# Two transformer stacks on one core: the residual part of the first stack's weight slabs computed on Pool instead of VectorE

**Profiler page.** The page is one execution under the profiler, slowest core; times in us unless marked ns, Lnnn a source line. Parts: engine busy times, 40 slices in busy tenths (PEclk is TensorE's granted clock), DMA queues, the critical chain, the costliest instruction groups (busy, mean ns, idle before and its releaser), DMA issues.

```text
span 4216.0 us, 55438 instructions
## 1 busy us (share of the span) xinstructions
PE 3866.8 (92%) x18900; PEld 3057.5 (73%) x18900; DVE 2212.9 (52%) x3228; ACT 1364.2 (32%) x2053; POOL 114.0 (3%) x381
## 2 busy tenths in 40 slices
PE   7998899999999898999997799889999978988997
PEld 6845777788876376878884677668888856766776
DVE  6563335644655533465446655365353566536445
ACT  5423433222353154332221233324132223324222
POOL 0001100000000010000000000000000000000000
PEclk9999899999999997999998899889999989999998
DMA  3243013222222600232221100111111111012221
GB/s 126 89 155 125 1 70 109 100 99 91 90 100 71 237 13 11 110 110 92 98 97 61 55 26 20 46 41 70 60 60 64 66 56 45 20 68 80 97 92 70
DMA packets 44775, 325.28 MB, mean 77 GB/s; under 512 B 5088, under 2 KB 5216, under 8 KB 6112
## 3 DMA queue, kind: packets, MB, share of 16 engines
q1 hardware_dynamic: 43920, 316.07, 20.6%
q10 hardware_dynamic: 720, 7.40, 0.5%
HBM read 321.36 MB, written 2.10 MB: 77 GB/s over the span
## 4 chain that ended last, share of the span: by engine, by line
PE 78%; DVE 9%; ACT 4%; issue 4%; DMA 3%; DVEq 2%; ACTq 1%; SPq 0%
PE psum L601 11%; PE psum L603 11%; PE psum L602 11%; PE psum L944 9%; PE psum L946 9%; PE psum L945 9%; PE psum L1057 3%; DMA wst<-weights 3%; PE psum L1032 3%; PE psum L803 2%; PE psum L669 2%; PE psum L1043 2%; DVE wlo L1543 2%; PE psum L646 2%; ACT whi L1167 2%
## 5 line engine op out<-in xcount | busy, mean ns | idle before, releaser
L1167 ACT ACTIVATE whi<-wst 128x2048 fp32r<-128x2048 f32 x248 | 473.7, 1910 | 822.0 <-PE psum L946 386.1
L1543 DVE TENSOR_TENSOR wlo<-wst,whi 128x2048 fp32r<-128x2048 f32 x248 | 568.0, 2290 | 209.1 <-ACT whi L1167 207.9
L601 PE MATMUL psum<-xh,whi 128*128 128x512 f32 x1328 | 525.2, 395 | 36.1 <-DVE wlo L1543 16.3
L602 PE MATMUL psum<-xl,whi 128*128 128x512 f32 x1328 | 521.6, 393 | 0.0
L603 PE MATMUL psum<-xh,wlo 128*128 128x512 f32 x1328 | 520.9, 392 | 0.0
L944 PE MATMUL psum<-xh,whi 128*128 128x512 f32 x944 | 380.0, 403 | 53.0 <-DVE xl L1961 41.7
L945 PE MATMUL psum<-xl,whi 128*128 128x512 f32 x944 | 373.4, 396 | 0.0
L946 PE MATMUL psum<-xh,wlo 128*128 128x512 f32 x944 | 373.0, 395 | 0.0
L601 PEld LDWEIGHTS psum<-xh,whi 128*128 128x128 f32 x1328 | 252.4, 190 | 94.6 <-issue 39.7
L603 PEld LDWEIGHTS psum<-xh,wlo 128*128 128x128 f32 x1328 | 252.2, 190 | 53.3
L602 PEld LDWEIGHTS psum<-xl,whi 128*128 128x128 f32 x1328 | 252.5, 190 | 52.9 <-issue 0.7
(11 more groups left out here) (297 smaller groups left out, 6788.5 us busy)
## 6 DMA issues: line engine op xcount, KB each, us to landing
wst<-weights SPq DMA_DIRECT2D x296, 1024.0 KB, 4.8
dft<-c_dft ACTq DMA_DIRECT2D x2, 2688.0 KB, 9.3
hT<-x_t SPq DMA_DIRECT2D x4, 512.0 KB, 7.5
out<-hT SPq DMA_DIRECT2D x1, 2048.0 KB, 6.3
masks<-c_masks SPq DMA_DIRECT2D x1, 1024.0 KB, 12.3
cT<-ctx_t ACTq DMA_DIRECT2D x1, 1024.0 KB, 6.4
ropes<-c_ropes ACTq DMA_DIRECT2D x1, 512.0 KB, 7.6
sm<-small ACTq DMA_DIRECT2D x1, 314.0 KB, 2.9
```

What stands on the lines that cost most here:

```text
L601: pe.matmul(ps[bank][:, :], w_hi, rh[:, k + k0, :], start=n == 0, stop=False)
L602: pe.matmul(ps[bank][:, :], w_hi, rl[:, k + k0, :], start=False, stop=False)
L1167: act.activation(m.whi[:, slot, :], m.wst[:, slot, :], ACT.Copy).then_inc(s.hi_ready, 1)
L1543: TT(m.wlo[:, slot, :], m.wst[:, slot, :], m.whi[:, slot, :].bitcast(F32), ALU.subtract).then_inc(s.lo_ready, 1)
```

**Old kernel.**

| what | value |
|---|---|
| time before, median of 3 (lowest to highest) | 4209.65 us (4208.31 to 4213.08) |
| profiled execution: its own time, its span | 4217.78 us, 4216.0 us |
| TensorE matmul busy | 3866.8 us (92%), 18900 instructions |
| VectorE busy | 2212.9 us (52%) |
| ScalarE busy | 1364.2 us (32%) |
| Pool busy | 114.0 us (3%), 381 instructions |
| VectorE `wlo<-wst,whi` 128x2048, both stacks | 248 times, 2290 ns mean, 568.0 us |
| ScalarE `whi<-wst` 128x2048, both stacks | 248 times, 1910 ns mean, 473.7 us |
| chain that ended last, by engine | PE 78%, DVE 9%, ACT 4%, issue 4%, DMA 3%, DVEq 2% |

**Computes.**

```python
def first_block(x, positions, attn_norm, w_in, idx_k_norm, sinks, w_a, w_b, w_c, w_o,
              mlp_norm, w_up, w_down, final_norm):
    h = x
    for l in range(DEPTH):
        u = rmsnorm(h, attn_norm[l])
        h = h + hybrid_mixer(u, positions, w_in[l], idx_k_norm[l], sinks[l],
                             w_a[l], w_b[l], w_c[l], w_o[l])
        u = rmsnorm(h, mlp_norm[l])
        h = h + jnp.square(jax.nn.relu(u @ w_up[l])) @ w_down[l]
    return rmsnorm(h, final_norm)

def hybrid_mixer(u, pos, w_in, idx_k_norm, sinks, w_a, w_b, w_c, w_o):
    ...
    (aq, ak, av, iq, ik, iw, bq, bk, bv, cq, ck, cv, gates) = split_columns(u @ w_in)
    ...
    g = jax.nn.sigmoid(gates.reshape(Bsz, L, N_BRANCHES, D_MODEL))
    merged = (g[:, :, 0] * (o_a.reshape(Bsz, L, -1) @ w_a)
              + g[:, :, 1] * (o_b.reshape(Bsz, L, -1) @ w_b)
              + g[:, :, 2] * (o_c.reshape(Bsz, L, -1) @ w_c))
    return merged @ w_o
```

**Change tried.** Pool runs the subtraction for the 148 split slabs of the first stack and for the first two of the second. It does so in slab order: the 18 projection slabs of a layer before it stages the queries, and the slabs from the merge to the end of the layer after its last staging. VectorE no longer has these 150 subtractions in its program; the second stack's later ones stay on VectorE.

```diff
@@ block.gpsimd
+            def split(slab, slot):
+                pool.wait_ge(s.hi_ready, slab + 3)
+                nc.gpsimd.tensor_tensor(m.wlo[:, slot, :], m.wst[:, slot, :], m.whi[:, slot, :].bitcast(F32),
+                                        ALU.subtract).then_inc(s.lo_ready, 1)
+
+            pool.sem_inc(s.lo_ready, 2)
             nc.gpsimd.memset(m.qs[:, :, :, :], 0.0)
             pool.drain()
             for l in range(DEPTH):
                 item0 = l * ITEMS1
+                for c in range(SL_ADA):
+                    split(l * SLABS1 + c, c % 2)
+                pool.drain()
                 hold(pool, s.rope_done, l * ROPES1 + ROPES1 + 2)
...
                             stage(item, par, 0, pick(m.CQ, i), par * HD, qb).then_inc(s.q_staged, 1)
-
+                pool.drain()
+                for c in range(SL_MERGE, SLABS1):
+                    split(l * SLABS1 + c, c % 2)
+
+            for c in range(2):
+                split(SLAB_BASE2 + c, c % 2)
+            pool.drain()
...
@@ block.vector
-            dve.sem_inc(s.lo_ready, 2)
...
-            split(0, 0)
...
-            split(1, 1)
...
-                for sl in range(2):
-                    split(slab0 + SL_MERGE + sl, sl)
...
-                            next_split(SL_MERGE + 5 * half + g, jp, 10)
...
-                            if b == 1:
-                                next_split(SL_MERGE + 5 * half + 3, jp, 10)
-                        next_split(SL_MERGE + 5 * half + 4, jp, 10)
...
-                stats(l * NORMS1 + 1, (slab0 + SL_WO + 3 + 2, (SL_WO + 3) % 2))
+                dve.drain()
+                stats(l * NORMS1 + 1)
...
-                        next_split(SL_MLP + 8 * q + 4 + sl)
...
             dve.sem_inc(s.o2_ready, 2)
+            dve.wait_ge(s.lo_ready, SLAB_BASE2 + 4)
```

More of the change, by code:

```diff
@@ L1568, in squares, with stats @@
                 TT(m.sq[:, 1, :], m.sq[:, 1, :], m.sq[:, 0, :], ALU.add)
-            def stats(n, split_between=None):
+            def stats(n):
                 dve.sem_inc(s.sq_ready, KT)
-                if split_between is not None:
-                    split(*split_between)
                 dve.wait_ge(s.sq_used, (n + 1) * KT + 2)
@@ L1694, in _ @@
                 TT(m.sinR[:, :], m.sinT[:, :], m.rstd[:, :], ALU.mult).then_inc(s.rstd_ready, 1)
-                def next_split(c, i=0, step=0):
-                    split(slab0 + c + 2 + i * step, c % 2)
                 def whole(ap):
@@ L1732, in _ @@
                            ALU.mult).then_inc(s.acc_free, 8)
-                    next_split(SL_A + sl)
                 with dve.Fori(0, 3) as i:
@@ L1740, in _ @@
                                    whole(col(m.BQK, 4 * i + j)), m.cosR, m.sinR, frees=1)
-                        next_split(SL_B + sl, i, 2)
                 dve.wait_ge(s.ik_stat, l + 1)
@@ L1760, in _ @@
                            ALU.mult).then_inc(s.acc_free, 1)
-                    next_split(SL_BV + sl)
                 for t in range(4):
@@ L1765, in _ @@
                     rotate((rope0 + r, r % 2), ps[(FR_C + t) % 4], whole(m.CQ[:, t, :]), m.cosR, m.sinR, frees=1)
-                    if t % 2:
-                        next_split(SL_C + t // 2)
                 rotate((rope0 + RP_C + 4, (RP_C + 4) % 2), ps[(FR_C + 4) % 4], whole(m.CK[:, :]), m.cosR, m.sinR, frees=1)
@@ L1882, in _ @@
                         tail(l * NORMS1 + 1, j, 16 + 8 * l)
-                    if sl < 3:
-                        next_split(SL_WO + sl)
                 dve.drain()
-                stats(l * NORMS1 + 1, (slab0 + SL_WO + 3 + 2, (SL_WO + 3) % 2))
+                stats(l * NORMS1 + 1)
                 for q in range(4):
@@ L1901, in _ @@
                                    ).then_inc(s.acc_free, 1)
-                            next_split(SL_MLP + sl, 8 * q + 2 * i, 1)
                     if q == 3:
```

**After the run.** The edit hardly moved the run time (+0.29%).

The changed kernel takes 4224.24 us (median of 8 runs, 4217.0 to 4229.51), the kernel before 4210.07 us (8 runs). The ratio is 1.0029, with a 95% interval of 1.0018 to 1.0039: slower by 12 us (7.6 to 16.4 us, the ratio times 4210).

A forecast was written before the change was run, and what follows sets the result against it. The prediction took TensorE to bound the first stack nearly everywhere, hiding most removed subtractions. Gains of 14.6 us less costs of 7 us gave about -8 us, so 4202 us, range 4192 to 4215.

The forecast's parts named there:

- a merge half: Merge, eight halves with rounding and subtraction already on the chain: about 0.3 us lost in each, 2 to 3 us together.
- the strongest other way: Pool takes 5.6 us or more, or slows VectorE's operations beside it: about 4219 us; chance of slower 0.13.
- Pool's price: Pool's time for one two-operand 128x2048 subtraction: taken as 3.8 us, 1.5 us slower than VectorE.
- The start: Start of the kernel, where short slabs leave no slack for Pool's slower subtraction: a cost of 1 to 2 us.
- In front of attention: After the modulation slabs, VectorE no longer does two subtractions before the first exponential: a gain of about 5 us, both layers.
- TensorE's wait for the V tiles: Before the V tiles, no subtraction precedes the index keys' norm: 2.3 us of each 3.7 us wait goes, 4.6 us gained.
- the half slabs of the projections: Two half slabs of projections, where TensorE already stands 1.4 us each time: a cost of 2 to 3 us.
- The final statistics: The subtraction ahead of the final statistics goes; with the one before the output projection's low parts, about 5 us gained.
- The low parts in front of the output projection: The last subtraction ahead of these low parts goes; with the one before the final statistics, about 5 us gained.

**Why the prediction was wrong.**

The change moved the first stack's weight-residual subtractions from VectorE to Pool. Forecast were 4202 us, 8 us less; measured were 4224 us, 12 us more by the ratio.

**Main cause.** While Pool runs its subtraction, a VectorE operation that begins then and reads both operands from SBUF stands still until Pool is done (92 of 92 in the trace). At the end of each layer's merge the last addition was held that way: 4.35 us instead of 0.69 (one before it took 4.84 us). TensorE then waited 4.4 us instead of about 2 for the merged activations, and after that longer wait its next eight matmuls came 0.43 us apart instead of 0.23, until 750.9 us in the first layer: the lower of its two clock levels, 1.2 GHz (mean granted clock 0.67 from 745.7 to 750.7 us, against 1.0 from 744 to 749 us before).

```profile
745.70:750.70 5.00, 3.48 (x8) 0.67 0.60 213
```

(A stretch of the changed kernel: from and to, its length, TensorE's busy us and matmuls, granted clock, the DMA engines' share, GB/s.) With Pool held back for one subtraction per layer, at unchanged length, merge and output projection took 204.6 us instead of 209.8 in both layers, and the ratio to the kernel before fell from 1.0029 to 0.9997. There the last addition took 0.69 us again while the one before it still took 4.84 us, and TensorE waited 0.8 us: the last addition was the costly one. The Trainium skill states the hold in "SBUF — State Buffer", section "Who interferes with whom": "A DVE instruction with two SBUF inputs contends with a GpSimd instruction that reads SBUF", and the loser waits for the whole instruction. The trace agrees: the held additions ended about 0.55 us after Pool's end, and operations with one operand in PSUM kept 0.69 us beside Pool.

**The step that failed.** The forecast priced a merge half at "about 0.3 us each since VectorE's own multiplications move earlier", 2 to 3 us in all, and left the slowing of VectorE to a clause of the strongest other way (4219 us). In its sum VectorE's remaining operations kept their old lengths. The merge cost 6.7 us a layer, 13.4 in all, and none of it remained when its subtractions went back to VectorE (203.1 us a layer, 203.1 before). Of the 6.7 us, 5.2 went with the one delayed subtraction: 3.6 us of TensorE's wait for the merged activations and 1.6 us of matmuls at the lower clock. The longer subtraction has its own share: TensorE's waits for the residual weights in the first layer's stage were 2.3 us before and 4.4 us in both kernels, 0.5 us for each of the four halves where 0.3 was forecast. The delayed kernel was still 1.5 us a layer above the kernel before: these 2.1 us more, 1.2 us less for the merged activations (0.8 against 2.0), and some 0.6 us that is not placed.

**Pool's price.** The forecast took 3.8 us, the middle of 2.0 (by Pool's memset) and 5.6 (by its copies); measured were 4.62 us. The Trainium skill's "GPSIMD Engine Reference", section 3, gives 4.5 us; the trace agrees (4498 ns at the least, 4614 median). By that price the forecast sum would, as an estimate, have been -6 us, still a gain: the price was not the main error.

**The start.** Forecast 1 to 2 us, measured 3.9. It was the same hold. The first low part of the activations took 4.38 us instead of about 0.74 beside Pool's first subtraction, and TensorE, which waits for it, began at 13.31 us instead of 11.37. A later one took 5.08 us beside Pool's second subtraction, and TensorE stood 2.2 us for it. With the second subtraction held back the stage took 36.88 us, 2.65 us less than in the changed kernel.

**The gains.** In front of attention the first exponential came 1.96 us after the last slab ahead of it had landed (365.71 to 367.67 us), instead of 4.54: 2.6 us a layer, 5 us in all, as forecast. TensorE's wait for the V tiles fell from 7.5 to 3.1 us, 4.4 against 4.6 forecast. But the forecast booked too little against it in the same stage: the waits at the half slabs of the projections grew from 2.8 to 7.6 us, and those for the index weights from 2.0 to 6.1 us. The half slabs had been priced at 2 to 3 us in all; the index weights stood in no term, and what delayed them was the hold again (the square of the index keys took 2.56 us instead of 0.68 beside Pool). From a layer's first sums to the landing of the last slab ahead of attention the first layer took 326.2 us before and after, the second 326.5 and 326.4: the gain at the V tiles did not reach the end. The stage kept 2.6 to 2.7 us a layer, which is the gain in front of attention alone. The final statistics gained 2.2 us. The low parts in front of the output projection, the other part of that forecast of about 5 us, became the main loss; with Pool held back there TensorE's wait for them fell to 1.6 us for both layers together, against 4.2 us before, so that gain existed as well.

**In sum.** Start 3.9, merge 13.4, projections to attention -5.3, MLP and final statistics -2.6 us: +9.3 us, inside the timed 7.6 to 16.4. Attention and the second stack, which differ by several us from trace to trace, are left out of this sum. With the subtractions of the merge and the first two back on VectorE, and the others on Pool, the kernel took 4196.28 us, ratio 0.9969 (0.9957 to 0.9980): gains were there, and the collisions at two places outweighed them. In that kernel's trace they stand ahead of attention (6.1 us for both layers) and in MLP and final statistics (2.6 us).

**What to carry to other kernels.**

Before work goes to Pool, list what VectorE does at the same time and where its operands lie: here operations with two SBUF operands that began during a Pool subtraction waited for its end, and those with one in PSUM did not. Such a hold costs nothing in most places (the MLP's `us` doubled to 1.39 us and the MLP was not slower), so look for the few where TensorE waits for the held result. There either start Pool after it (ratio 0.9987 with one start per layer and one at the beginning delayed) or leave the work on VectorE (0.9969 with the merge and the first two given back, the best of these kernels). An edit that frees one held operation may only hold the next: that is harmless when nothing waits for the next one, and useless when TensorE does.

**What the runs showed of the hardware that was not expected.**

- The hold lasts as long as Pool does: the additions beside Pool took 2.00, 4.84 and 4.35 us, by how much of Pool's 4.6 us was still to run. Pool itself lost little (4498 to 5017 ns).
- A multiplication of one SBUF tile by one scalar per partition was held too: 4.68 us beside Pool, 0.49 us alone. The scalars also lie in SBUF, and whether they or the kind of operation matter is not shown. The Trainium skill's "SBUF — State Buffer", section "Who interferes with whom", names `tensor_scalar` among the operations that can take the shared ports; this one row agrees. A reciprocal of one SBUF tile was not held: 3.35 us before and beside Pool.
- Attention took 212.9 to 220.9 us over all eight traces, with granted clocks of 0.86 to 0.95 in stretches of it; this spread of up to 8 us is larger than most effects here, and its cause stays open.
